# Moving one small prompt multiplication across the expert boundary in VectorE's program

### What does this kernel compute?

```python
D_MODEL = 1024; N_EXPERTS = 16; D_EXPERT = 2048; EC_CAPACITY = 2

def expert_choice_ffn(h, w_router, w_gate, w_up, w_down):
    B, T, D = h.shape
    cap = EC_CAPACITY * T // N_EXPERTS          # 128 sample tokens, 32 prompt tokens for each expert
    aff = jax.nn.softmax((h @ w_router).astype(jnp.float32), axis=-1)
    g, idx = lax.top_k(jnp.swapaxes(aff, 1, 2), cap)
    xe = jax.vmap(lambda hb, ib: hb[ib])(h, idx)
    hid = (jax.nn.silu(jnp.einsum('becd,edf->becf', xe, w_gate))
           * jnp.einsum('becd,edf->becf', xe, w_up))
    ye = jnp.einsum('becf,efd->becd', hid, w_down) * g[..., None].astype(h.dtype)
    return jax.vmap(lambda yb, ib: jnp.zeros((T, D), yb.dtype).at[ib.reshape(-1)].add(
        yb.reshape(-1, D)))(ye, idx)
```

### What was edited?

`prompt_hid(e + 1, 1)`, one 128x64 multiplication, is called from another place in VectorE's program. It stood behind `weight_rest(e + 1, 0)` and ahead of the three multiplications that make `ye` and `yep` of expert e. Now it is the first call of chunk 0 of expert e + 1, behind those three and behind `gather_column(e + 2)`, and ahead of `weight_rest(e + 1, 1)`. This holds for all 15 turns from one expert to the next; for expert 0 the call stays where it was, ahead of the loop. The programs of the other engines and the number of instructions stay as they are.

```diff
@@ -1782,7 +1782,7 @@
                     en, cn = (e, c + 1) if c + 1 < NCH else (e + 1, 0)
-                    if 0 < c and cn < NG8 and (en == e or not last_one):
+                    if cn < NG8 and (en == e or not last_one) and (e, c) != (0, 0):
                         prompt_hid(en, cn)
                     if c == NG8 + 1 and not last_one:
                         prompt_rows(e + 1)
@@ -1798,8 +1798,6 @@
                         weight_rest(e, c + 1)
                     elif not last_one:
                         weight_rest(e + 1, 0)
-                if not last_one:
-                    prompt_hid(e + 1, 1)
                 dve.wait_ge(down_ready, e * ND4 + 8)
                 for h in range(2):
                     cols = slice(512 * h, 512 * h + 512)
```

### What did one profiled run look like?

The page is one execution under the profiler, slowest core; times in us unless marked ns, Lnnn a source line. Parts: engine busy times, 40 slices in busy tenths (PEclk is TensorE's granted clock), DMA queues, the critical chain, the costliest instruction groups (busy, mean ns, idle before and its releaser), DMA issues.

```text
span 2873.1 us, 49953 instructions
## 1 busy us (share of the span) xinstructions
PE 2705.0 (94%) x21599; PEld 2016.7 (70%) x21599; DVE 1711.3 (60%) x2017; ACT 1248.0 (43%) x1772; POOL 184.8 (6%) x175
## 2 busy tenths in 40 slices
PE   5999998999899999966999999999999999999994
PEld 3555585666566687735777877787778777887783
DVE  4008886676323234455667676767677676767674
ACT  3000015555212123233555565555556565655554
POOL 0000001110000000000001110111011101110000
PEclk9999998999999999977999999999999999999997
DMA  7222212100333354173888887988788878988884
GB/s 251 76 85 74 73 47 52 17 1 1 88 88 88 88 152 172 72 234 132 263 285 283 285 276 270 298 278 283 269 295 284 281 269 283 296 279 273 281 281 163
DMA packets 457489, 543.50 MB, mean 189 GB/s; under 512 B 26305, under 2 KB 409388, under 8 KB 457291
## 3 DMA queue, kind: packets, MB, share of 16 engines
q1 hardware_dynamic: 449610, 519.60, 55.4%
q0 software_dynamic: 7680, 20.98, 3.3%
HBM read 513.27 MB, written 27.28 MB: 188 GB/s over the span
## 4 chain that ended last, share of the span: by engine, by line
PE 90%; DVE 5%; ACT 2%; DMA 1%; SPq 1%; issue 1%; POOL 0%; DVEq 0%; ACTq 0%; POOLq 0%
PE bank L624 85%; PE bank L627 5%; ACT arena L1176 1%; DVE arena L1529 1%; ACT arena L1174 1%; DVE arena L1695 0%; DMA arena<-in_w_ada 0%; DVE arena L1694 0%; DVE arena L1827 0%; DVE arena L1697 0%; DVE arena L1539 0%; SPq L387 0%; DVE slot_lo L1757 0%; SPq L381 0%; DMA yacc<-arena 0%
## 5 line engine op out<-in xcount | busy, mean ns | idle before, releaser
L624 PE MATMUL bank<-arena 128*64 128x128 f32 (+8 forms) x3696 | 756.2, 417 | 64.2 <-ACT arena L1176 14.1
L1757 DVE TENSOR_TENSOR slot_lo<-slot,e_hi 128x2048 fp32r<-128x2048 f32 x256 | 579.3, 2289 | 167.1 <-ACT e_hi L1315 163.3
L624 PEld LDWEIGHTS bank<-arena 128*128 128x128 f32 (+4 forms) x3696 | 433.8, 166 | 346.6 <-issue 242.4
L1315 ACT ACTIVATE e_hi<-slot 128x2048 fp32r<-128x2048 f32 x256 | 481.5, 1917 | 2.0 <-DMA xhat<-arena 2.0
L624 PE MATMUL bank<-e_hi,xe_hi 128*128 128x512 f32 x1024 | 418.0, 408 | 0.0
L624 PE MATMUL bank<-e_hi,xe_lo 128*128 128x512 f32 x1024 | 404.7, 395 | 0.0
L624 PE MATMUL bank<-slot_lo,xe_hi 128*128 128x512 f32 x1024 | 400.3, 391 | 0.0
L624 PE MATMUL bank<-slot,arena 128*32 128x128 f32 (+1 forms) x10240 | 365.0, 297 | 5.6 <-DVE arena L1767 2.8
L624 PEld LDWEIGHTS bank<-slot,arena 128*32 128x32 f32 x10240 | 286.2, 111 | 72.5 <-issue 33.9
L1761 DVE TENSOR_TENSOR slot_lo<-slot,e_hi 128x2048 fp32r<-128x2048 f32 x128 | 289.1, 2292 | 77.8 <-ACT e_hi L1317 77.8
L627 PE MATMUL bank<-arena 128*128 128x128 f32 (+4 forms) x1423 | 208.0, 280 | 56.0 <-DVE arena L1703 25.4
(11 more groups left out here) (185 smaller groups left out, 2530.0 us busy)
## 6 DMA issues: line engine op xcount, KB each, us to landing
slot<-in_w_gate_e SPq DMA_DIRECT2D x128, 1024.0 KB, 5.7
slot<-in_w_up_e SPq DMA_DIRECT2D x128, 1024.0 KB, 9.0
slot<-in_w_down_e SPq DMA_DIRECT2D x128, 1024.0 KB, 6.8
arena<-in_w_in SPq DMA_DIRECT2D x68, 512.0 KB, 5.1
arena<-in_w_ada SPq DMA_DIRECT2D x48, 512.0 KB, 4.7
arena<-in_w_conv_pw SPq DMA_DIRECT2D x24, 256.0 KB, 5.5
arena<-in_w_attn_o SPq DMA_DIRECT2D x24, 256.0 KB, 5.3
yacc<-arena SPq DMA_DIRECT2D x10, 512.0 KB, 2.6
```

The source lines that it names most:

```text
L624: return nc.tensor.matmul(out, lhsT, rhs, start=start, stop=stop)
L1315: A_(halves(e_hi[c % 2])[:, :, rows4, :], halves(slot[q])[:, :, rows4, :], ACT.Copy).then_inc(ehi_ok, 1)
L1757: V_.tensor_tensor(halves(slot_lo[q])[:, :, rows4, :], halves(slot[q])[:, :, rows4, :], halves(e_hi[c % 2])[:, :, rows4, :].bitcast(F32), ...
```

### What were the times without the change?

| | |
|---|---|
| time, median of 3 runs | 2874.83 us (2872.85 to 2874.92) |
| time of the profiled execution | 2874.83 us |
| its span | 2873.1 us |
| TensorE matmul (PE) busy | 2705.0 us, 94% |
| TensorE weight load (PEld) busy | 2016.7 us, 70% |
| VectorE (DVE) busy | 1711.3 us, 60% |
| ScalarE (ACT) busy | 1248.0 us, 43% |
| chain that ended last | PE 90%, DVE 5%, ACT 2% |
| first and last `prompt_hid` | 1325.0 and 2794.7 us |

### What was expected?

TensorE was taken to bound the expert stage; waits of 14 x 1.28 + 1.1 = 19 us on top of 2874.8 us gave 2894 us, 0.7% slower, with a range of 2889 to 2899 us.

### What happened to the run time?

Run time went up by 0.79%.

The changed kernel takes 2895.27 us (median of 4 runs, 2894.12 to 2898.88) against 2873.84 us for the kernel before on the same chip: slower by 21.4 us, a ratio of 1.0079 with a 95% interval of 1.0062 to 1.0094. The profiled execution has a span of 2893.5 us.

The account below looks back on a forecast made before the run.

Parts of the forecast that it names:

- TensorE bounds the expert stage: Expert stage: matmuls busy 94.97 of 95.00 us in one expert, so any delay in TensorE's order reaches the end.
- The moved multiplication releases prompt chunk 3 too late: Each turn: the multiplication ends near 1992.39 us, chunk 3 needs it at 1991.17 us, so TensorE stands still until about 1992.45 us.
- the last turn: Last turn between experts, which has no index copies: a TensorE wait of about 1.1 us.
- The size: 1.28 us a turn, 19 us in all: TensorE's idle time at the turns: 14 x 1.28 us plus 1.1 us at the last, 19 us.
- The end of the multiplication: VectorE at a turn: after the change the moved multiplication ends near 1992.39 us, with chunk 2 starting at 1989.33 us.
- half way through the pair's busy time: TensorE at a turn: chunks 2 and 3 run 3.70 us from 1989.33 us, so chunk 3 begins at 1991.17 us.
- 0.6 us of slack before the change: At a turn before the change: the multiplication ended at 1990.56 us, some 0.6 us ahead of chunk 3's need.
- ye 0.13 us earlier is worth nothing: VectorE at each turn: ye starts about 0.13 us earlier, worth nothing, since only the scatter waits for it.
- ScalarE's copy moves along and costs nothing further: ScalarE at each turn: its copy of chunk 3 and what hangs on it move with TensorE, at no further cost.
- The counter-case, that the gap is given back or hidden in the queue of matmuls: Later TensorE waits vanish or the matmul queue hides the gap: time stays 2874.8 us; within 0.2% had chance 0.04.
- The 0.03 us of idle time in an expert: TensorE in one expert before the change: idle time of 0.03 us, taken to speak against the gap being given back.

### Why was the prediction right, with one term too small?

The kernel was forecast at 2894 us and took 2895.27 us. The forecast added 19 us to 2874.83 us; the kernel before, measured beside the changed one, took 2873.84 us, and the change costs 21.4 us. So the time came out closer, at 1.3 us, than the loss that was forecast, which was 2.4 us too small: about 1 us of that closeness was luck with the starting value.

**TensorE bounds the expert stage.** Right. Before, its matmuls were busy for 94.97 of 95 us in an expert; after, for 93.72 us, and the loss reached the end undiminished. Nothing gave it back later.

**The moved multiplication releases prompt chunk 3 too late.** Right, and this is the main cause of the outcome. At each of 15 turns TensorE now stands idle for up to 1.24 us until the multiplication that VectorE does behind `ye`, `yep` and two index copies, and the turn from the first matmul of chunk 2 to the first sample matmul is 5.08 us instead of 3.63 us. The loss of 1.45 us is more than the idle time, because the trace has the matmuls of chunk 2 end 1.95 us after their first start, while chunk 3 began 1.77 us after it before the change. 15 times 1.45 us is 21.8 us, less 0.11 us for the last turn; the medians differ by 21.4 us. That this wait is all of it was shown by letting TensorE do prompt chunk 3 after the first sample chunk, so that it needs the multiplication some 5 us later: the kernel then took 2875.47 us with the new order on VectorE and 2874.66 us with the old one. And the loss follows the work put ahead of the multiplication: 0.29 us a turn behind one half of `ye`, 0.94 us behind both, 1.45 us behind all.

**The size: 1.28 us a turn, 19 us in all.** The term that was mis-sized; it measured 1.45 us. The end of the multiplication was placed well (3.05 us after chunk 2's first matmul; forecast 3.06 us). Two things around it were not. The way from there to the first matmul of chunk 3 was allowed 0.06 us, with no row behind it, and took 0.15 us. And chunk 3 was taken to begin half way through the pair's busy time, 1.84 us after chunk 2's first matmul, while in the trace of before the 65th of the 128 records starts 1.77 us after the first; that makes 0.07 us. The split itself costs hardly anything: chunk 3 takes 1.88 us to the next group instead of 1.86 us. The 0.15 us could be read from the trace of before, in the same expert stage, where chunk 5 waits by the program for the multiplication of chunk 3 (start us, us, engine, line, operation):

```profile
1439.11 0.22 DVE L1767 TENSOR_TENSOR arena<-bank,arena 128x64 f32<-128x64 f32 x1
1439.45 1.72 PEld L624 LDWEIGHTS bank<-slot,arena 128*32 128x32 f32 x64 [0.22 <-issue]
```

The multiplication ends at 1439.33 us; the weight loads of chunk 5 begin 0.12 us later and its matmuls 0.15 us later. The Trainium skill, Perfetto Trace Analysis, section "Summary: the profiler window per engine type", says that the semaphore's way lies outside the windows that a profile shows for VectorE and TensorE; the trace agrees, as the chain of work that ended last has 0.14 us of "issue" between the moved multiplication and chunk 3. For the last turn 1.1 us was forecast; it has no index copies, and its wait of 1.13 us is 0.11 us shorter than the others.

**0.6 us of slack before the change.** Too large: it was 0.40 us. Chunk 3 began at 1991.10 us and not at 1991.17 us, and the release, whose multiplication ended at 1990.56 us, takes its 0.15 us here too. With the multiplication behind one half of `ye`, 0.66 us later, chunk 3 began 2.04 us after chunk 2's first matmul instead of 1.77 us, about 0.26 us late, which gives the same slack. The sum used chunk 3's start, but not the slack.

**ye 0.13 us earlier is worth nothing.** Right. `ye` begins 1.02 us after chunk 2's first matmul instead of 1.14 us, and only the scatter uses it; GpSimd's scatter had waited some 80 us for it either way.

**ScalarE's copy moves along and costs nothing further.** Right. The copy of chunk 3 waits 2.85 us for TensorE instead of 1.41 us, and the remainder behind it follows, but TensorE's next pair of prompt chunks takes 3.81 us before and after the change.

**The counter-case, that the gap is given back or hidden in the queue of matmuls.** It didn't come. The 0.03 us of idle time in an expert, on which the forecast leaned, shows less than it seems to: the next two pairs of prompt chunks took 3.81 and 3.87 us before, against 3.63 us at the turn, because chunks 5 and 7 begin only 0.15 us after the multiplications that release them, and modelled matmul ends cover most of these waits. But the gap at the turn didn't shorten them: the two pairs take 3.81 and 3.87 us after the change too.

### What carries over to other kernels?

A call may look free to move because the engine that makes it has idle time (VectorE was busy for 60% of the span): ask who waits for its count, when that engine asks for it, and how much work the new place puts ahead. With the bounding engine dense, every microsecond past the slack reaches the end, once for each turn; count the way from VectorE to TensorE with it, which took 0.15 us here. And when an experiment gives the wrong time, look for a second effect in its trace before the theory is dropped: here 15 us were 4.4 us of the cause under test and 10 us of a pause that another engine's gather brought.

### What did the runs show of the hardware that was not expected?

TensorE paused in the middle of a prompt chunk, with no semaphore to wait for, when the end of GpSimd's second gather instruction (0.89 us) fell there: 0.55 us without a weight load, 0.28 us of idle time in the matmuls, and some 0.70 us more for the pair of chunks. With one half of `ye` ahead of the multiplication this came behind 14 of 15 turns (the last has no gather behind it), 13 times at about the same record and once when the second instruction had just begun, and made some 10 us; with the gather held back to a sample chunk it was gone and the kernel took 2878.31 us instead of 2888.16 us. That the pause belongs to where the gather lies is shown by this; by what way the one holds up the other isn't. (The kernel before has one such pause as well, of 0.3 us, in its first expert, again at the end of the second gather instruction.) The end of a gather instruction alone doesn't make a pause: in the kernel before the second one behind the first turn ends at 1439.29 us, between the weight loads of chunks 4 and 5, and chunk 5 begins 0.15 us after the multiplication that releases it, no later than elsewhere; and in the first expert of the changed kernel it ends at 1329.11 us in the middle of chunk 3, and TensorE goes on. The Trainium skill, SBUF — State Buffer, section "Who interferes with whom", has TensorE's ports wait for no other engine, and only VectorE and GpSimd share a pair; if so, the pause isn't one at the ports, and no run here shows where it arises.

The waits of 1.24 us didn't lower the clock that TensorE was granted: it is 1.00, the level of 2.4 GHz, in the stretch of 95 us that holds such a wait, as before.
